# Ten modulation tiles moved from the projections to attention and heads; decays stacked into one product

## What was changed

The number of tiles added beside the projections falls from 96 to 86 (`STREAM_TILES`), so 42 are late: 4 ahead of the first maximum of the scores, 10 in the attention tiles, 13 (9 and 4) beside the context product, 15 in the heads. The sum of part 5 moves behind the context product, into bank 5, and the combined rows into the gap between the 9 and the 4 tiles. The last sum goes to the down stage, into bank 6, its bias is loaded in the MLP. The decay's three products become one: 66 rows of mask, 4 rows of the upper part and 4 rows of the rest lie stacked over 100 partitions, against a selection matrix of as many rows. The first head's scores product now waits for the sum of part 5.

```diff
+D_HI, D_LO = NT, 96
+D_ROWS = D_LO + 4
...
 IN_STREAM = 6
+STREAM_TILES = 86
...
-_fixed = IN_STREAM * KT - sum(_first.values())
+_fixed = STREAM_TILES - sum(_first.values())
...
-    _to = round(IN_STREAM * KT * sum(_weight[:_n + 1]) / sum(_weight))
+    _to = round(STREAM_TILES * sum(_weight[:_n + 1]) / sum(_weight))
...
-LATE = (ADA_PARTS - IN_STREAM) * KT
-
-LATE_TILES, LATE_AFTER, LATE_HEADS = [2, 2, 2, 2, 2], 8, [4, 4, 4, 2]
-assert sum(LATE_TILES) + LATE_AFTER + sum(LATE_HEADS) == LATE
+LATE = ADA_PARTS * KT - STREAM_TILES
+
+LATE_FIRST, LATE_TILES, LATE_AFTER, LATE_HEADS = 4, [2, 2, 2, 2, 2], [9, 4], [4, 4, 4, 3]
+assert LATE_FIRST + sum(LATE_TILES) + sum(LATE_AFTER) + sum(LATE_HEADS) == LATE
+SUM_BANK = [7] * (IN_STREAM - 1) + [5]
...
+    decay = at("decay", [D_ROWS, 2, TOK], 52)
+    decay_r = at("decay_r", [D_ROWS, 2, TOK], 52, F32R)
+    decay_top = at("decay_top", [D_ROWS, 2, TOK], 58, F32R)
+    sel_r = at("sel_r", [D_ROWS, ML_HEADS * NT], 191.6875, F32R)
...
             sp.wait_ge(split_done, NS)
             sp.dma_start(wm[:], io["w_m"]).then_inc(mem_in, 16)
-            sp.dma_start(bias5[:], io["bias25"][3]).then_inc(row_in, 16)
...
+            for rows in (slice(0, D_HI), slice(D_HI + 4, D_LO)):
+                sp.dma_start(decay[rows], io["mask"][rows]).then_inc(mask_in, 16)
             sp.wait_ge(arow_sent, 16)
-            sp.dma_start(arow[:], arow_d).then_inc(mem_in, 16)
+            for r in (D_HI, D_LO):
+                sp.dma_start(decay[r:r + 4], arow_d).then_inc(mask_in, 16)
             sp.dma_start(wuv[:], io["w_uv"]).then_inc(mem_in, 16)
...
-            sp.wait_ge(dve_ada_done, IN_STREAM * KT)
-            sp.dma_start(mask[:], io["mask"]).then_inc(mask_in, 16)
+            sp.wait_ge(dve_ada_done, STREAM_TILES)
             fetch_stream(3)
...
-            act.wait_ge(mem_in, 48)
-            nc.scalar.activation(arow_hi[:], arow[:], ACT.Copy).then_inc(decay_hi, 1)
+            act.wait_ge(mask_in, 64)
+            nc.scalar.activation(decay_top[D_LO:], decay[D_LO:], ACT.Copy).then_inc(decay_hi, 1)
...
-            act.wait_ge(mask_in, 16)
-            nc.scalar.activation(mask_r[:], mask[:], ACT.Copy).then_inc(mask_ready, 1)
+            nc.scalar.activation(decay_r[0:D_LO], decay[0:D_LO], ACT.Copy).then_inc(mask_ready, 1)
...
+            for m in range(LATE_FIRST):
+                add_ada_late(m)
             top(0)
             top(1)
-            keep_mod_row(IN_STREAM - 1)
             for i in range(len(TILES)):
-                if i == 1:
-                    fold_rows()
                 scale(i)
                 if i + 2 < len(TILES):
                     top(i + 2)
-                for m in range(sum(LATE_TILES[:i]), sum(LATE_TILES[:i + 1])):
+                for m in range(LATE_FIRST + sum(LATE_TILES[:i]), LATE_FIRST + sum(LATE_TILES[:i + 1])):
                     add_ada_late(m)
             dve.wait_ge(decay_hi, 1)
-            nc.vector.tensor_tensor(arow_lo[:], arow[:], arow_hi[:].bitcast(F32), ALU.subtract).then_inc(decay_lo, 1)
+            nc.vector.tensor_tensor(decay_r[D_LO:], decay[D_LO:], decay_top[D_LO:].bitcast(F32), ALU.subtract)\
+              .then_inc(decay_lo, 1)
             dve.wait_ge(p_turned, len(TILES))
             nc.vector.memset(ctxT[:, KVK * ROWS:], 0.0).then_inc(ctx_kept, 1)
-            late = sum(LATE_TILES) + LATE_AFTER
-            for m in range(sum(LATE_TILES), late):
-                add_ada_late(m)
+            late = LATE_FIRST + sum(LATE_TILES)
+            for tiles in LATE_AFTER:
+                for m in range(late, late + tiles):
+                    add_ada_late(m)
+                if late == LATE_FIRST + sum(LATE_TILES):
+                    keep_mod_row(IN_STREAM - 1)
+                    fold_rows()
+                late += tiles
...
             xn_lo(0)
             lo_weights(ML_HEADS - 1)
-            keep_mod_row5()
...
+            keep_mod_row5()
             dve.wait_ge(ln2_in, 32)
             dve.wait_ge(gate2_kept, 2)
             join_down()
...
-                elif i == 2:
-                    pe.wait_ge(row_ready, IN_STREAM)
                 elif i > 2:
                     pe.wait_ge(exp_ready, i - 2)
...
             pe.wait_ge(ckv_kept, 2)
-            sum_dve(IN_STREAM - 1)
             for i in range(2, len(TILES)):
...
+            sum_dve(IN_STREAM - 1)
             pe.wait_ge(ctx_kept, 5)
 
             def decays(hd, d):
 
                 who = sel_r[:, hd * NT:(hd + 1) * NT]
-                half = LAT // 2
-                for part in range(3):
-                    cols = slice(part * CTX, (part + 1) * CTX)
-                    dst = ps[0:NT, 6 * d + part // 2, part % 2 * CTX:(part % 2 + 1) * CTX]
-                    nc.tensor.matmul(dst, who, arow_hi[:, d, cols], start=True, stop=False)
-                    mm = nc.tensor.matmul(dst, who, arow_lo[:, d, cols], start=False, stop=(part == 0))
-                    if part:
-                        mm = nc.tensor.matmul(dst, ident_r[:], mask_r[:, d, (part - 1) * half:part * half], start=False, stop=True)
+                nc.tensor.matmul(ps[0:NT, 6 * d, CTX:], who, decay_r[:, d, 0:CTX], start=True, stop=True)
+                mm = nc.tensor.matmul(ps[0:NT, 6 * d + 1, :], who, decay_r[:, d, CTX:], start=True, stop=True)
                 mm.then_inc(a_done, 1)
...
                 if hd:
                     pe.wait_ge(s_used, hd)
+                else:
+                    pe.wait_ge(row_ready, IN_STREAM)
...
                 mm.then_inc(y_done, 1)
-            pe.wait_ge(w_lo_kept, ML_HEADS - 1)
-            turn_weights(ML_HEADS - 1)
-
-            sum_late()
+                if b == 0:
+                    pe.wait_ge(w_lo_kept, ML_HEADS - 1)
+                    turn_weights(ML_HEADS - 1)
+
             pe.wait_ge(w_lo_kept, ML_HEADS)
...
-                if k == 1:
-                    pe.wait_ge(row_ready, IN_STREAM + 1)
-                elif k >= 2:
+                if k >= 2:
                     pe.wait_ge(g_ready, k - 1)
...
+                if n == DOWN0 + 16:
+
+                    pe.wait_ge(upT_kept, CT)
+                    sum_late()
                 if n == DOWN0 + 22:
```

More of the change, by code:

```diff
@@ L157 @@
     _m = _to
-assert _m == IN_STREAM * KT
-LATE = (ADA_PARTS - IN_STREAM) * KT
-LATE_TILES, LATE_AFTER, LATE_HEADS = [2, 2, 2, 2, 2], 8, [4, 4, 4, 2]
-assert sum(LATE_TILES) + LATE_AFTER + sum(LATE_HEADS) == LATE
+assert _m == STREAM_TILES
+LATE = ADA_PARTS * KT - STREAM_TILES
+LATE_FIRST, LATE_TILES, LATE_AFTER, LATE_HEADS = 4, [2, 2, 2, 2, 2], [9, 4], [4, 4, 4, 3]
+assert LATE_FIRST + sum(LATE_TILES) + sum(LATE_AFTER) + sum(LATE_HEADS) == LATE
+SUM_BANK = [7] * (IN_STREAM - 1) + [5]
 DVE_ADA_ALL = [(n, x) for n in sorted(DVE_ADA) for x in DVE_ADA[n]]
@@ L237 @@
     "bias25": [4, 4, 512], "xT": [P, KT, TOK], "xnat": [KT, P, TOK], "z_w": [NU, P, 1024],
-    "kr_rot": [ROPE, 2 * LAT + ROPE], "b_gate": [ML_HEADS, 4], "sel": [ML_HEADS, ML_HEADS * NT], "pick": [P, 4, 4], "spread": [4, 2, P],
+    "kr_rot": [ROPE, 2 * LAT + ROPE], "b_gate": [ML_HEADS, 4], "sel": [D_ROWS, ML_HEADS * NT], "pick": [P, 4, 4], "spread": [4, 2, P],
     "w_uv": [P, KVK, HEADS * VD], "w_m": [P, 2, ML_HEADS, 2, P], "w_v": [KT, P, ML_INNER],
     "stream": [NW, P, D], "ln": [4, D], "fold": [P, NT + OWN],
-    "x_own": [NT, D], "xT_own": [P, KT, NT], "rot_own": [ROPE, 2, NT], "own": [P, LB, NT], "mask": [NT, 2, LAT],
+    "x_own": [NT, D], "xT_own": [P, KT, NT], "rot_own": [ROPE, 2, NT], "own": [P, LB, NT], "mask": [D_LO, 2, TOK],
     "valid": [NT, NP], "order": [NT, NT],
@@ L270, in build_program @@
     pick = at("pick_s", [P, 4, 4], 2.4375)
-    sel = at("sel_s", [ML_HEADS, ML_HEADS * NT], 2.5)
+    sel = at("sel_s", [D_ROWS, ML_HEADS * NT], 2.5)
     gbias = at("gbias", [ML_HEADS, 4], 3.5625)
@@ L310, in build_program @@
     own = at("own_s", [P, LB, NT], 193.5)
-    mask = at("mask_s", [NT, 2, LAT], 194.5625)
     dve_w = [at(f"dve_w{i}", [P, ADA], kb) for i, kb in enumerate((194.5625, 152, 156, 164, 168))]
@@ L316, in build_program @@
     mod_row = [at("mod_row0", [4, 512], 203), at("mod_row1", [4, 512], 205)]
-    mod_row5 = at("mod_row5", [4, 512], 172)
-    bias5 = at("bias5", [4, 512], 28)
+    mod_row5 = at("mod_row5", [4, 512], 148)
     gain_rows = at("gain_rows", [4, 512], 30)
@@ L618, in _ @@
                 if n == JOIN - 1:
-                    sp.wait_ge(row_ready, IN_STREAM + 2)
+                    sp.wait_ge(dve_ada_done, ADA_PARTS * KT)
                     sp.dma_start(gain_r[:], io["ln"][0].partition_broadcast(NT)).then_inc(ln1_in, 16)
@@ L622, in _ @@
                 if n == GATE0 + 60:
+                    sp.dma_start(mod_row5[:], io["bias25"][3]).then_inc(row_in, 16)
                     sp.wait_ge(x1a_ready, 1)
@@ L653, in fetch_late @@
                 if m < 4:
-                    pool.wait_ge(dve_ada_done, IN_STREAM * KT - 4 + m)
+                    pool.wait_ge(dve_ada_done, STREAM_TILES - 4 + m)
                 else:
```

(38 more changed lines are left out.)

## What the kernel has to compute

```python
mod = (jax.nn.silu(c) @ w_ada[layer] + b_ada[layer]).reshape(c.shape[0], 1, N_MOD, D_MODEL)
y, yc = token_mixer(modulate(x, mod, 0), modulate(xc, mod_c, 0), ...)
x = layer_norm(ALPHA * x + mod[..., 2, :] * y, ln1_g[layer], ln1_b[layer])
f = conv_ffn(modulate(x, mod, 3), w_up[layer], ffn_conv_w[layer], ffn_conv_b[layer], w_down[layer])
x = layer_norm(ALPHA * x + mod[..., 5, :] * f, ln2_g[layer], ln2_b[layer])
# in the token mixer: attention, and for each mLSTM head and direction
dmat = jnp.where(lower, bc[..., :, None] - bc[..., None, :] + ic[..., None, :], -jnp.inf)
p = jnp.exp(dmat - m_t[..., None]) * jnp.einsum("bhtd,bhsd->bhts", qc, kc)
```

## Where the time went without the edit

| | before |
|---|---|
| median of 3 (us) | 1087.44 (1087.21 to 1128.4) |
| the profiled execution (us) | 1090.06 |
| its span on the slowest core (us) | 1088.5 |
| spans of the 8 cores (us) | 1070.3 to 1088.5 |
| granted clock, mean of a core | 0.931 to 0.951 |
| PE busy | 889.1 us (82%), 4292 matmuls |
| DVE busy | 606.4 us (56%) |
| ACT busy | 372.9 us (34%) |
| DMA | 315.74 MB, mean 290 GB/s |
| chain that ended last | PE 43%, DMA 32%, DVE 12%, issue 5% |

### Profiler output for the unedited kernel

One profiled execution on the slowest core, in us unless ns is written; L12 is line 12 of the kernel. 1 busy time (PEld: TensorE's weight loads), 2 busy tenths in 40 slices (PEclk: granted clock), 3 DMA queues, 4 the chain that ended last, 5 costly groups with the idle time before them and its releaser, 6 DMA issues.

```text
span 1088.5 us, 12600 instructions; the slowest of 8 cores (1070.3 to 1088.5 us)
## 1 busy us (share of the span) xinstructions
PE 889.1 (82%) x4292; PEld 552.4 (51%) x4292; DVE 606.4 (56%) x610; ACT 372.9 (34%) x399; POOL 208.1 (19%) x213
## 2 busy tenths in 40 slices
PE   3598897489898868799999897989798898876755
PEld 0265463366666755366687555555455555521211
DVE  0223145876767662758655777877978877500003
ACT  0223121321221212223322553777577776400000
POOL 0000011122222210111000000055855444500000
PEclk9998898799999999988899897999999999999998
DMA  8999959688999998675188898899999999999993
GB/s 266 328 329 338 330 186 319 211 279 283 336 323 318 320 308 271 204 269 193 54 262 264 251 330 260 278 333 343 340 333 336 322 331 343 338 335 344 336 335 122
DMA packets 60430, 315.74 MB, mean 290 GB/s; under 512 B 7225, under 2 KB 7873, under 8 KB 36031
## 3 DMA queue, kind: packets, MB, share of 16 engines
q1 hardware_dynamic: 41935, 247.81, 68.8%
q0 software_dynamic: 18432, 67.12, 18.9%
HBM read 314.28 MB, written 0.57 MB: 289 GB/s over the span
## 4 chain that ended last, share of the span: by engine, by line
PE 43%; DMA 32%; DVE 12%; issue 5%; ACT 4%; POOL 2%; DVEq 0%; SPq 0%; POOLq 0%; ACTq 0%
PE ps L1908 15%; DMA ring<-stream 12%; DMA wada<-ada 7%; DMA dve_w<-ada 6%; DVE ring_lo L1379 4%; DMA raw<-z_w 4%; PE ps L1562 3%; DVE dve_acc L1143 3%; ACT s_hi L946 2%; DMA wv<-w_v 2%; PE ps L1536 2%; PE ps L1892 2%; PE ps L1527 2%; PE ps L1561 1%; PE ps L2012 1%
## 5 line engine op out<-in xcount | busy, mean ns | idle before, releaser
L1379 DVE TENSOR_TENSOR ring_lo<-ring,s_hi 128x2048 fp32r<-128x2048 f32 (+1 forms) x107 | 251.3, 2373 | 60.9 <-ACT s_hi L946 60.8
L946 ACT ACTIVATE s_hi<-ring 128x2048 fp32r<-128x2048 f32 (+1 forms) x107 | 197.7, 1862 | 76.4 <-PE ps L1908 61.3
L1908 PE MATMUL ps<-s_hi,x_st 128*128 128x512 f32 (+1 forms) x352 | 142.6, 411 | 32.0 <-DVE ring_lo L1379 31.8
L1908 PE MATMUL ps<-ring_lo,x_st 128*64 128x512 f32 (+1 forms) x352 | 137.4, 401 | 0.0
L1143 DVE SCALAR_TENSOR_TENSOR dve_acc<-dve_w,cT_s,dve_acc 128x1024 f32<-128x1024 f32 x90 | 115.3, 1281 | 35.3 <-DMA dve_w<-ada 30.2
L647 POOL DMA_DIRECT2D dve_w<-ada x96 | 51.3, 535 | 342.9 <-DVE dve_acc L1143 177.5
L2012 PE MATMUL ps<-ring,h_all 128*64 128x512 f32 x352 | 83.9, 600 | 38.9 <-DMA ring<-stream 37.7
L1049 DVE TENSOR_TENSOR w_lo<-raw,w_hi 128x1024 fp32r<-128x1024 f32 x22 | 26.9, 1224 | 139.5 <-ACT w_hi L730 139.3
L1908 PEld LDWEIGHTS ps<-s_hi,x_st 128*128 128x128 f32 (+1 forms) x352 | 58.4, 166 | 78.7 <-issue 51.8
L665 POOL TENSOR_TENSOR conv<-gT,vecs 128x256 f32<-128x256 f32 x11 | 24.3, 2213 | 285.3 <-ACT gT L993 285.3
L1425 DVE TENSOR_TENSOR down_sb<-ps,gate 128x512 f32<-128x512 f32 x2 | 1.4, 691 | 131.7 <-PE ps L2012 131.7
(11 more groups left out here) (278 smaller groups left out, 1583.4 us busy)
## 6 DMA issues: line engine op xcount, KB each, us to landing
ring<-stream SPq DMA_DIRECT2D x148, 1024.0 KB, 16.1
dve_w<-ada POOLq DMA_DIRECT2D x96, 512.0 KB, 9.0
wada<-ada SPq DMA_DIRECT2D x32, 1024.0 KB, 15.9
raw<-z_w SPq DMA_DIRECT2D x56, 512.0 KB, 9.3
late_w<-ada POOLq DMA_DIRECT2D x32, 512.0 KB, 5.0
wv<-w_v SPq DMA_DIRECT2D x16, 512.0 KB, 5.6
xT_s<-xT SPq DMA_DIRECT2D x4, 1536.0 KB, 18.8
xnat_s<-xnat SPq DMA_DIRECT2D x16, 384.0 KB, 7.9
```

What stands on the lines that cost most here:

```text
L946: nc.scalar.activation(s_hi[:, n % HI, cols], ring[SLOT_OF[n]][:, cols], ACT.Copy).then_inc(s_hi_ready, 1)
L1379: nc.vector.tensor_tensor(ring_lo[SLOT_OF[n]][:, cols], ring[SLOT_OF[n]][:, cols], s_hi[:, n % HI, cols].bitcast(F32), ALU.subtract).then_ ...
L1908: mm = nc.tensor.matmul(dst[0:rows, :], lhs, w[:, cols], start=first and p == 0, stop=last and p == len(stationary) - 1)
```

## On the chip

New time over old: 0.9947, so faster.

| | before | changed |
|---|---|---|
| median of 10 executions each (us) | 1087.26 | 1081.86 |
| lowest (us) | 1084.18 | 1075.58 |
| the profiled execution (us) | 1090.06 | 1081.33 |
| its slowest core's span (us) | 1088.5 | 1079.7 |

The ratio to the kernel before is 0.9947, 95% interval 0.9923 to 0.9972: 5.4 us by the medians. On another chip the changed kernel took 1076.51 us and the kernel before 1083.83 us, ratio 0.9938 (0.9910 to 0.9965). The change makes the kernel faster, clear of noise, and by half a per cent where 1.7% was forecast.

What follows compares the result with a forecast made beforehand. Transfers were taken to bound 260 to 400 us, the chain over the engines 425 to 540 us. Terms 12 + 3 + 3.5 + 3 - 3 gave 18.5 us gained: 1069 us, range 1057 to 1083.

Steps and rivals of the forecast that it cites:

- Projections: Transfer-bound stretch, 260 to 400 us: ten 512 KB tiles leave, 16.1 us of transfers, counted as 12 us gained.
- Ten additions behind the projections: DVE behind the projections: ten additions cost 12.8 us, most in idle time; 3 us counted against the gain.
- DMA has room: From 425 to 540 us: the chain runs over the engines and the transfers are not the limit; no size given.
- The rival named in the prediction: Ten additions (12.8 us) and 10 us of load waits join the chain, projections gain 5 us: 1095 us; no separate chance.
- Decays: Heads: 16 matmuls replace 64, 14 us of PE go, 3.5 us a head; DVE takes over, so 3 us gained.
- The 14 us of PE work: Decay products in the heads: 7.4, 6.6 and 5.6 us of PE before, about 5.5 us with 16 matmuls.
- Row sums and combined rows moved behind the context product: Around the score tiles: about 5 us of waits and adds go, 1.8 us return behind the context product; 3 us gained.
- The last row sum moved to the down stage: The late 3.53 us sum leaves the chain for the down stage, where PE waits for the ring: 3.5 us gained.
- The gain reaches the end: At the join the ring is full again, so the summed gain of 18.5 us shows in the kernel's time.

Runs made afterwards that it cites:

- second trace: The changed kernel itself, unaltered, run again on a third chip beside the kernel before: ratio 0.9938 (0.9910 to 0.9965).

## Review

### Why the prediction was wrong

The forecast gain of 18.5 us came as 5.4 us (1087.26 to 1081.86 us). The main cause is that moving ten modulation tiles was worth nothing. They gave back 13.3 us in the projections (400.6 us to the last projection product with ten tiles left out, 413.9 us with them back there) and cost 13.3 us behind them (113.9 us from that product to the token sums in the changed kernel, 100.6 us with ten tiles left out). The 13.3 us of the projections are good to some 5 us, since this stage varies so much between traces of the same tile count. The gain that is left, ratio 0.9947, is that of the rest of the change: with the tiles alone put back beside the projections the ratio was 0.9906, no worse, and with the tiles and the 64 decay products both put back the kernel took 1071.95 us where the whole change took 1076.51 us on the same chip. All stage times here are medians of cores 4 to 7, from one traced execution of each kernel.

- **Projections, 12 us forecast: right.** Ten tiles less in a stage where the DMA share had been 1.00 gave 13.1 us by the first trace (417.9 to 404.8 us), 13.3 us by the kernels with ten tiles left out and put back.
- **Ten additions behind the projections, 3 us forecast: this step failed.** The prediction took most of their 12.8 us to lie in DVE's idle time, and said that DMA has room there. They cost 13.3 us. In the heads DVE's idle time had been waits for PE (9.3 us for the heads' scores products), and the rest of the same change had used it up before the tiles came: with the tiles alone put back it is 0.3 us (core 5). In the changed kernel PE waits 9.7 us for DVE's turned weights, 0.7 us before. DVE's idle time in attention did hide a part: its waits for the attention scores are 16.1 us with ten tiles left out and 8.9 us in the changed kernel (core 5). Nor did loads land in time: "DMA has room" held on average (share 0.72 between 425 and 460 us before the change), but with the late tiles added it is 0.98 between 420 and 440 us (core 3). There, beside four ring units and `wuv`, one tile took 18.5 us to land, and DVE's waits for late tiles rose from 6.2 to 13.2 us on core 3. With 38 of the 42 late tiles loaded in 16 KB in place of 512 KB, all additions kept, the way from the last projection product to the token sums took 104.5 in place of 113.9 us. The rival named in the prediction, ten additions and their waits for loads on the chain, had this mechanism; its 12.8 and 10 us were too much, and so was its loss in the projections, for which it left 5 us of gain.
- **Decays, 3 us forecast: nothing, in the changed kernel.** With 64 products of 256 columns done again in place of the 16 stacked ones, the way from the last projection product to the token sums took 113.2 us, 113.7 and 113.9 us without. DVE leads there. With the tiles back, so that DVE is relieved, the same work costs 2.4 us (102.8 and 100.4 us). So the term was about right for a kernel that didn't move the tiles, and void in this one: two parts of one change spent the same slack. The 14 us of PE work that it started from were mis-sized as well: the groups' busy times of 7.4, 6.6 and 5.6 us overlap. The 64 products of the kernel before occupied PE for 12.3 us and not 19.6 (core 5, from the first start of each head's products to the start of what follows), and the stacked ones take about 0.8 us a head where the clock is at its upper level, 3.3 us in all and not 5.5: some 9 us went, not 14. The products done again, against one stationary operand, occupied PE for 1.93 us a head where the kernel before has 2.93, so the runs put back only half of what was taken out. The Trainium skill says in "Perfetto Trace Analysis", Identifying the Most-Contended Engine, that matmul busy share is not a good measure of how close one is to roofline, because pipelined instructions look smaller in the trace. This trace agrees that products overlap, but here they look larger, not smaller: 0.27 us is shown and 0.12 us lies from start to start.
- **Row sums and combined rows moved behind the context product, 5 us less and 1.8 us back: right.** The scores took 25.4 in place of 30.3 us, 4.9 us less, and the way from the context product to the heads 15.1 in place of 13.0 us.
- **The last row sum moved to the down stage, 3.5 us forecast: none of it came.** It left this place on PE, as planned, but from the last head's scores product to the token sums it takes 16.2 us in the changed kernel and 13.6 before, and with tiles and decay work back 13.7. In the changed kernel PE waits 4.0 us there for DVE, 1.5 before (core 3), and its clock is 0.65 from 501.5 us to the token sums (core 5, second trace). With both back PE waited 2.9 us for DVE, 1.8 before (core 5), and its work ran at a lower granted clock, 0.68 in these 14 us against 0.88, so the 32 products of `wuv` took 7.4 in place of 5.4 us. That is 3.1 of the 3.5 us, but neither was tested alone, so the cause of this miss is not shown.
- **The gain reaches the end: right in the traces.** The token sums start 12.5 us earlier and the last product of the down stage 11.4 us earlier (1066.9 and 1055.5 us), the slowest core's span is 8.8 us shorter. The medians of ten executions differ by only 5.4 us. Part of the difference is that the profiled execution of the kernel before (1090.06 us) was longer than its median; the rest is not accounted for, and one trace of each kernel doesn't settle it.

Not separated is why, with tiles and decay work both back, the heads still take 32.9 us from first to last scores product where they took 37.6: one operand with one number of rows for all decays saves about 1 us a head (2.93 and 1.94 us), and the clock of core 5 over the heads was 0.95 there and 0.82 before (rows below), but no run held either fixed.

### What to carry to other kernels

Work moved "into an engine's idle time" is free only if that idle time isn't a wait for the engine that the same change makes faster: look at who ended the wait, take that away, and see whether the slack is still there. A mean DMA share over a long stretch hides where it is full: here the share was 0.98 for 20 us and one 512 KB tile landed after 18.5 us, and at a share of 0.76 to 0.81 another still took 11 us. And size PE work from the starts of products in the timeline, not from a group's summed busy time.

### What the runs showed of the hardware

Products of 256 float32r columns with the same stationary operand started 0.12 us apart (0.17 us for the second after a change), those with another one 0.20 to 0.27 us apart, although each is shown with 0.27 to 0.33 us (kernel before, core 5, first head). The weights were loaded anew for every product in either case. Where the operand changed, so did its rows (4 and 66), and no run separates the two; 16 products against one operand of 100 rows started 0.12 us apart as well. The granted clock also varies between executions where the code is the same: over the first 200 us core 3 had 0.83 in one trace of the changed kernel and 0.93 in the other. And it moves between neighbouring stretches. Windows of core 5, kernel before, what follows the heads and then the heads (stretch, length, busy us and instructions by engine, granted clock, DMA share, GB/s):

```profile
516.00:530.00 14.00, 12.11 (x62) 7.91 (x63) 10.33 (x18) 3.78 (x7) 0.30 (x1) 0.88 0.22 73
477.00:516.00 39.00, 38.52 (x184) 25.61 (x183) 27.49 (x44) 11.94 (x19) 5.50 (x11) 0.82 0.55 205
```

and with tiles and decay work back:

```profile
500.00:514.00 14.00, 11.07 (x61) 10.22 (x60) 11.70 (x20) 4.31 (x7) 0.67 (x2) 0.68 0.23 77
467.00:500.00 33.00, 30.05 (x186) 23.90 (x187) 28.26 (x46) 11.53 (x18) 5.66 (x11) 0.95 0.66 223
```

In the kernel before PE was busy 38.52 of 39 us in the heads, at 0.82, and had 0.88 behind them. With tiles and decay work back it was busy 30.05 of 33 us in the heads, at 0.95, and had 0.68 behind them: the time at the lower of the two levels (1.2 GHz) lay mostly behind the heads and no longer in them. The 32 products of `wuv` took 5.4 us in the one and 7.4 us in the other, so a stretch of 14 us is not to be judged without its clock.
